# Weight chunks of 1 MB: 128 rows of 8 KB, or two blocks of 128 rows of 4 KB

## The chip, the cores and the metric

The kernel runs on the eight cores of one Trainium2 chip. Each core is given its own inputs and makes its own part of the output; nothing is exchanged. The metric is the device time in microseconds (us) of the slowest core. Before the change the median of three runs is 448.38 us (448.27 to 450.36).

## The reference

One decoder layer over 256 tokens of width 2048, in float32. After an RMSNorm, one wide projection of 18 parts feeds two attention mixers; their gated outputs are projected up, merged under two sigmoid gates, projected out and added to the input. A second norm and a gate add a per-layer embedding.

```python
h = _rms(x, norm_g[i])
proj = h @ w_in[i]
(nq, nkc, nvc, nks, nvs, nkw, nvw, ng, nz,
 dq, dk, dv, iq, ik, iw, dz, mg_nsa, mg_dsa) = jnp.split(proj, split_points, axis=-1)
...
o_nsa = o_nsa * jax.nn.silu(nz)
...
o_dsa = o_dsa * jax.nn.silu(dz)
y = jax.nn.sigmoid(mg_nsa) * (o_nsa @ w_up_nsa[i]) + jax.nn.sigmoid(mg_dsa) * (o_dsa @ w_up_dsa[i])
x = x + y @ w_out[i]
x = x + (p[i] @ w_ple_proj[i]) * jax.nn.sigmoid(_rms(x, ple_norm_g[i]) @ w_ple_gate[i])
```

The weights outweigh everything else: one core reads 147 MB, nearly all of it weights, each used once.

## The kernel before, in words

Cores work in pairs. A pair takes 64 of the 256 tokens; within the pair each core makes one half of the 2048 output columns. Both cores of a pair compute their own heads and keys from weights that the host has put in order for them.

All weights of a core come as one stream of chunks, in the order of the list `BLOCKS` (line 63): `small`, the projections (`iq`, `nq`, `kc`, ... `mg3`), the up projections (`un0` to `ud1`), `out0` and `out1`, `ple`, and the gate (`ga`, `gb`). The host lays each chunk out as it will lie on the chip. A full chunk is 1 MB: 128 partitions with `CHUNK` = 2048 floats (8 KB) each, in DRAM 128 rows of 8 KB one after the other. `_chunks` and `compress` make these layouts. `small` has rows of 6.5 KB. The gate's chunks are column stretches of one array whose rows are 64 KB long; eight have pieces of 6 KB, then three of 4 KB and two of 2 KB.

On the chip the chunks pass through `ring`, which has `RING` = 11 slots of 1 MB. SyncE (SP) issues every load, in stream order, after four loads of the input x (line 277, rows of 4 KB). Ahead of chunk c it waits until chunk c - 11 has been used (line 281), then issues one transfer into slot c mod 11 (line 283); the landing raises that slot's semaphore. No other queue loads weights. ScalarE's queue brings a few small tables at the start.

TensorE takes the chunks in the same order. `own` (line 868) multiplies the core's 64 tokens, held as the stationary side, by the chunk. `every` (lines 887 to 889) multiplies all 256 tokens for the key blocks `kc`, `ks`, `dk` and `kw`, in three products with rounded high and low parts; ScalarE makes the high part of such a chunk (line 409) and VectorE the low part (line 704). `compress` (line 903) handles `c1` and `c2`. When the last matmul of a chunk is done it raises `chunk_used`, on which SP waits. In between, TensorE does the attention's own small matmuls; the norms, softmaxes and gates run on the other engines.

The change touches the source's layout and the transfer at line 283. It doesn't touch the order of the chunks, the ring, or any consumer: what lands in a slot is the same.

Of the kernel before, what the change touches and what calls it, by code (L numbers as in the profile page):

```python
# [25 lines left out]
P = 128  # L26
# [9 lines left out]
HID = 256  # L36
# [22 lines left out]


CHUNK = 4 * N

BLOCKS = [("small", 1), ("iq", 8), ("nq", 8), ("kc", 4), ("nz", 8), ("mg0", 8), ("ks", 4), ("c1", 4), ("c2", 4),
          ("dq", 8), ("dk", 4), ("dz", 8), ("kw", 4), ("mg1", 8), ("mg2", 8), ("mg3", 8),
# [7 lines left out]
RING = 11  # L72
# [28 lines left out]
def build(nc, x_t, vec_d, p_t, w2_d, w_small, w_common, w_out, w_gate, w_ple, out):  # L101
    ctx = ExitStack()

    def sb(name, shape, stack=None, dtype=F32):
        return (stack or ctx).enter_context(nc.sbuf_tensor(name, shape, dtype))

    def sem(name):
        return ctx.enter_context(nc.semaphore(name))

    with ctx:  # L110
        with ExitStack() as raw:
            ring = sb("ring", [P, RING, CHUNK], raw)

        w_lo = sb("w_lo", [P, RING, CHUNK], None, F32R)
        x_own = sb("x_own", [P, KD, OWN])
# [75 lines left out]
        with ExitStack() as early:  # L191
# [11 lines left out]
            work = sb("work", [P, T], early)  # L203
        w_hi = sb("w_hi", [P, HI, CHUNK], None, F32R)
        junk = sb("junk", [P, N])
# [25 lines left out]
        landed = [sem(f"landed{s}") for s in range(RING)]  # L231
# [26 lines left out]
        sources = {0: w_small}  # L258
# [15 lines left out]
        @block.sync  # L274
        def _(sp):
            for c in range(4):
                sp.dma_start(hT[:, 4 * c:4 * c + 4, :], x_t[c].rearrange("p (k t) -> p k t", t=T)).then_inc(x_in[c], 16)
            for c in range(N_CHUNKS):
                if c >= RING:

                    sp.wait_ge(chunk_used, c - RING + 1)
                src = sources[c]
                sp.dma_start(ring[:, c % RING, 0:src.shape[-1]], src).then_inc(landed[c % RING], 16)

            for n, name, half in ((0, "ga", 0), (0, "ga", 1), (1, "gb", 0)):
                cols = GATES[name][0]
                sp.wait_ge(out_ready, n + 1)
                sp.dma_start(out[:, half * N + cols.start:half * N + cols.stop],
                             g_t[half * OWN:(half + 1) * OWN, cols]).then_inc(stored, 16)
            sp.wait_ge(stored, 64)  # L290
# [88 lines left out]
        def _(act):  # L379
# [176 lines left out]
            for name, (cols, _) in GATES.items():  # L556
                act.wait_ge(chunk_used, END[name])
                s.activation(g_t[:, cols], acc[bank_of(name)][:, 0:cols.stop - cols.start], ACT.Tanh, scale=half_rstd[:, 0:1]).then_inc(g_tanh, 1)
# [6 lines left out]
        def _(dve):  # L565
# [266 lines left out]
            for n, (cols, _) in enumerate(GATES.values()):  # L832
                dve.wait_ge(g_tanh, n + 1)
                v.scalar_tensor_tensor(out=g_t[:, cols], in0=g_t[:, cols], scalar=1.0, in1=ple[:, cols], op0=ALU.add,
                                       op1=ALU.mult).then_inc(g_step, 1)
                dve.wait_ge(g_step, n + 1)
                v.tensor_tensor(g_t[:, cols], g_t[:, cols], x2[:, 0, cols], ALU.add).then_inc(out_ready, 1)
# [307 lines left out]
CORES = 8  # L1145


def _chunks(w, per):

    return w.reshape(-1, per, P, w.shape[1]).transpose(0, 2, 1, 3).reshape(-1, P, CHUNK)  # L1150


# [75 lines left out]
```

## Time and profile before

| what | value |
|---|---|
| median of three runs | 448.38 us (448.27 to 450.36) |
| span of the profiled execution, slowest core | 453.6 us |
| spans of all eight cores | 451.7 to 453.6 us |
| bytes moved by DMA on that core | 147.55 MB, mean 325 GB/s |
| TensorE matmul, weight load, VectorE, ScalarE, GpSimd busy | 81%, 42%, 25%, 19%, 4% |
| share of the main DMA queue | 96.7% of 16 engines' span |

The span is the time from the first to the last instruction of one profiled execution; the page gives no other time for it. Both the span and the runs are of the slowest core. The DMA share is the mean over a core's 16 DMA engines of the time in which they had a packet in hand; a packet that waits for memory counts as busy. So a high share doesn't tell how fast the engines could go; for that, bytes and packets must be set against time, size by size. A packet here is one contiguous piece, a row of a chunk; the packets under 512 B are mostly the updates of semaphores that close a transfer on each engine.

### The profile page before, as it was taken

Reading aid. Unit: us, or ns where it says so; the run is one execution under the profiler, and the core shown is the slowest. Engines: PE = TensorE matmul, PEld = TensorE weight load, DVE = VectorE, ACT = ScalarE, POOL = GpSimd, SP = SyncE. Lnnn points to the kernel's source line nnn. Section 1 sums busy time; section 2 is a strip of 40 time slices with the busy share of each in tenths; the row PEclk is TensorE's granted clock in tenths of the full one; section 3 lists DMA queues with packets and bytes.
Section 4 is the critical chain, followed back from the end, with each engine's and each line's share of the span. In section 5 each row is a group of like instructions: output and inputs, shape, how many; then the busy total and the mean of one; then the engine's idle time right before and its main releaser. Section 6 shows DMA issues by size and latency. Waiting matters only on the chain.

```text
span 453.6 us, 4685 instructions; the slowest of 8 cores (451.7 to 453.6 us)
## 1 busy us (share of the span) xinstructions
PE 369.7 (81%) x1965; PEld 188.5 (42%) x1965; DVE 111.2 (25%) x231; ACT 87.4 (19%) x151; POOL 18.6 (4%) x49
## 2 busy tenths in 40 slices
PE   0599995999948998749999999999966676686656
PEld 0594333873306852227736844434411212131223
DVE  3915116290003410034214313233101010010101
ACT  3604024310113121032134112332100000000000
POOL 3001000004000010001010010000000000000010
PEclk9999997999997998988999999999999899999999
DMA  7999999999999999999999999999999999999992
GB/s 207 326 337 335 333 341 332 334 328 334 333 342 337 332 334 332 339 336 337 339 338 333 337 332 339 329 338 334 337 338 337 331 341 331 340 334 332 335 313 95
DMA packets 21941, 147.55 MB, mean 325 GB/s; under 512 B 2592, under 2 KB 2976, under 8 KB 5408
## 3 DMA queue, kind: packets, MB, share of 16 engines
q1 hardware_dynamic: 21408, 146.84, 96.7%
q10 hardware_dynamic: 512, 0.42, 0.4%
q8 instruction: 15, 0.25, 0.2%
q14 instruction: 6, 0.05, 0.0%
HBM read 146.99 MB, written 0.26 MB: 325 GB/s over the span
## 4 chain that ended last, share of the span: by engine, by line
DMA 44%; PE 43%; DVE 4%; issue 4%; ACT 3%; SPq 1%; POOL 0%; DVEq 0%; ACTq 0%
DMA ring<-in_w_common 22%; PE acc L868 14%; PE acc L887 7%; DMA ring<-in_w_out 7%; DMA ring<-in_w_ple 7%; PE acc L889 7%; PE acc L888 7%; DMA ring<-in_w_gate 5%; PE acc L923 3%; DMA ring<-in_w_small 3%; DVE w_lo L704 2%; PE aux_s L1040 1%; ACT prob L525 1%; ACT w_hi L409 1%; PE acc L903 1%
## 5 line engine op out<-in xcount | busy, mean ns | idle before, releaser
L868 PE MATMUL acc<-ring,h_own 128*64 128x512 f32 x576 | 134.1, 607 | 9.4 <-DMA ring<-in_w_common 9.4
L868 PEld LDWEIGHTS acc<-ring,h_own 128*64 128x64 f32 x576 | 38.5, 138 | 84.1 <-issue 72.0
L887 PE MATMUL acc<-w_hi,hT_hi 128*128 128x512 f32 x128 | 53.6, 419 | 16.0 <-DVE w_lo L704 16.0
L704 DVE TENSOR_TENSOR w_lo<-ring,w_hi 128x2048 fp32r<-128x2048 f32 x16 | 36.6, 2292 | 67.4 <-ACT w_hi L409 67.4
L889 PE MATMUL acc<-w_lo,hT_hi 128*128 128x512 f32 x128 | 52.6, 411 | 0.0
L888 PE MATMUL acc<-w_hi,hT_lo 128*128 128x512 f32 x128 | 52.5, 410 | 0.0
L868 PE MATMUL acc<-ring,yT 128*64 128x512 f32 x128 | 31.0, 604 | 15.7 <-DMA ring<-in_w_out 15.5
L868 PE MATMUL acc<-ring,oT 128*64 128x512 f32 x128 | 32.2, 631 | 14.0 <-DMA ring<-in_w_common 14.0
L409 ACT ACTIVATE w_hi<-ring 128x2048 fp32r<-128x2048 f32 x16 | 30.5, 1915 | 67.2 <-PE acc L889 39.4
L887 PEld LDWEIGHTS acc<-w_hi,hT_hi 128*128 128x128 f32 x128 | 25.8, 201 | 25.1 <-issue 19.4
L888 PEld LDWEIGHTS acc<-w_hi,hT_lo 128*128 128x128 f32 x128 | 25.8, 202 | 5.6
L889 PEld LDWEIGHTS acc<-w_lo,hT_hi 128*128 128x128 f32 x128 | 25.6, 200 | 5.9
L923 PE MATMUL acc<-ring,hT 128*128 128x64 f32 x64 | 13.9, 422 | 16.4 <-DMA ring<-in_w_small 16.4
L868 PEld LDWEIGHTS acc<-ring,oT 128*64 128x64 f32 x128 | 8.6, 142 | 36.8 <-DMA ring<-in_w_common 20.8
L868 PEld LDWEIGHTS acc<-ring,yT 128*64 128x64 f32 x128 | 8.0, 136 | 36.0 <-DMA ring<-in_w_out 21.4
L868 PE MATMUL acc<-ring,x2T 128*64 128x384 f32 (+1 forms) x128 | 16.1, 387 | 6.8 <-DMA ring<-in_w_gate 6.6
L923 PEld LDWEIGHTS acc<-ring,hT 128*128 128x128 f32 x64 | 13.7, 332 | 16.4 <-DMA ring<-in_w_small 16.4
L800 DVE SCALAR_TENSOR_TENSOR mg_t<-mg_t,acc 128x512 f32<-128x512 f32 x4 | 2.8, 688 | 46.3 <-PE acc L868 46.3
L868 PEld LDWEIGHTS acc<-ring,x2T 128*64 128x64 f32 x128 | 7.5, 136 | 15.0 <-DMA ring<-in_w_gate 8.6
L388 ACT ACTIVATE yT<-aux_t 128x512 f32<-128x512 f32 x2 | 1.2, 597 | 52.2 <-PE aux_t L912 52.2
L811 DVE TENSOR_SCALAR x<-acc 128x512 f32<-128x512 f32 x2 | 1.4, 692 | 37.9 <-PE acc L868 37.9
L553 ACT ACTIVATE ple<-acc 128x512 f32<-128x512 f32 x1 | 0.6, 597 | 45.3 <-PE acc L868 45.3
(192 smaller groups left out, 246.8 us busy)
## 6 DMA issues: line engine op xcount, KB each, us to landing
ring<-in_w_common SPq DMA_DIRECT2D x112, 1024.0 KB, 24.3
ring<-in_w_out SPq DMA_DIRECT2D x16, 1024.0 KB, 32.1
ring<-in_w_gate SPq DMA_DIRECT2D x8, 768.0 KB, 29.0
hT<-in_x_t SPq DMA_DIRECT2D x4, 512.0 KB, 9.6
ring<-in_w_gate SPq DMA_DIRECT2D x3, 512.0 KB, 23.7
ring<-in_w_ple SPq DMA_DIRECT2D x1, 1024.0 KB, 31.8
ring<-in_w_small SPq DMA_DIRECT2D x1, 832.0 KB, 13.1
ring<-in_w_gate SPq DMA_DIRECT2D x2, 256.0 KB, 19.3
```

Of the source, the lines that this page charges most:

```text
L409: s.activation(w_hi[:, i % HI, :], ring[:, c % RING, :], ACT.Copy).then_inc(w_rounded, 1)
L525: s.activation(prob[:, br, :], prob[:, br, :], ACT.Exp, bias=neg_mx[:, br:br + 1], accum_out=rowsum[:, br + 1 if br < 2 else 3:br + 2 if b ...
L704: v.tensor_tensor(w_lo[:, slot, :], ring[:, slot, :], w_hi[:, i % HI, :].bitcast(F32), ALU.subtract).then_inc(w_split, 1)
L800: v.scalar_tensor_tensor(out=g, in0=g, scalar=1.0, in1=acc[b][:, :], op0=ALU.add, op1=ALU.mult).then_inc(acc_out[b], 1)
L811: v.tensor_scalar(x2[:, pr, :], acc[b][:, :], 0.5, None, ALU.mult).then_inc(x2_ready, 1)
L868: e = mm.matmul(o[half * OWN:(half + 1) * OWN, 0:width], src[:, kt, :], w[:, (2 * k + half) * width:(2 * k + half + 1) * width], start=(kt ...
L887: mm.matmul(o[t][:, :], high, w_hi[:, i % HI, cols], start=(kt == 0), stop=False)
L888: mm.matmul(o[t][:, :], low, w_hi[:, i % HI, cols], start=False, stop=False)
L889: e = mm.matmul(o[t][:, :], high, w_lo[:, slot, cols], start=False, stop=(kt == KD - 1))
L903: e = mm.matmul(o[tile * NBP:(tile + 1) * NBP, 0:HID], xf[:, kv, pos, :], w[:, k * HID:(k + 1) * HID], start=(pos < 4), stop=(pos >= CLEN ...
L923: mm.matmul(o[:, t * ID:(t + 1) * ID], hT[:, kt, t * P:(t + 1) * P], w[:, kt * SMALL:kt * SMALL + ID], start=(kt == 0), stop=(kt == KD - 1))
L1040: e = mm.matmul(aux[b][half * OWN:(half + 1) * OWN, out_cols], stationary[:, half * OWN:(half + 1) * OWN], moving[half], start=starts[0], ...
```

## The change

Each full chunk is laid out in DRAM as two blocks, one after the other: block 0 holds the first 4 KB of all 128 partitions, block 1 the second 4 KB. The load walks partition, then half, so that an engine moves 4 KB from block 0 and 4 KB from block 1, 512 KB further on, for each partition. The chunk still is one transfer into one slot. `small` and the gate's chunks stay as they are; the new test of `src.shape[0] == 2` tells the two kinds apart when the program is built.

```diff
+ROW = CHUNK // 2
...
-                src = sources[c]
-                sp.dma_start(ring[:, c % RING, 0:src.shape[-1]], src).then_inc(landed[c % RING], 16)
+                src, slot = sources[c], ring[:, c % RING, :]
+                if src.shape[0] == 2:
+                    sp.dma_start(slot.rearrange("p (h n) -> p h n", h=2),
+                                 src.rearrange("h p n -> p h n")).then_inc(landed[c % RING], 16)
+                else:
+                    sp.dma_start(slot[:, 0:src.shape[-1]], src).then_inc(landed[c % RING], 16)
...
+def _row_halves(chunks):
+
+    return np.ascontiguousarray(chunks.reshape(-1, P, 2, ROW).transpose(0, 2, 1, 3))
+
+
 def _chunks(w, per):
 
-    return w.reshape(-1, per, P, w.shape[1]).transpose(0, 2, 1, 3).reshape(-1, P, CHUNK)
+    return _row_halves(w.reshape(-1, per, P, w.shape[1]).transpose(0, 2, 1, 3).reshape(-1, P, CHUNK))
...
     def compress(w):
-        return np.asarray(w[0]).reshape(4, 8, P, HID).transpose(0, 2, 1, 3).reshape(4, P, CHUNK)
+        return _row_halves(np.asarray(w[0]).reshape(4, 8, P, HID).transpose(0, 2, 1, 3).reshape(4, P, CHUNK))
```

## Rows read from the trace of the kernel before

**Rows 1.** The page: the span, and DMA share (tenths) and rate in 40 slices.
```profile
span 453.6 us, 4685 instructions; the slowest of 8 cores (451.7 to 453.6 us)
...
DMA  7999999999999999999999999999999999999992
GB/s 207 326 337 335 333 341 332 334 328 334 333 342 337 332 334 332 339 336 337 339 338 333 337 332 339 329 338 334 337 338 337 331 341 331 340 334 332 335 313 95
```

**Rows 2.** The page: the chain that ended last, by engine and by line.
```profile
DMA 44%; PE 43%; DVE 4%; issue 4%; ACT 3%; SPq 1%; POOL 0%; DVEq 0%; ACTq 0%
DMA ring<-in_w_common 22%; PE acc L868 14%; PE acc L887 7%; DMA ring<-in_w_out 7%; DMA ring<-in_w_ple 7%; PE acc L889 7%; PE acc L888 7%; DMA ring<-in_w_gate 5%; PE acc L923 3%; DMA ring<-in_w_small 3%; DVE w_lo L704 2%; PE aux_s L1040 1%; ACT prob L525 1%; ACT w_hi L409 1%; PE acc L903 1%
```

**Rows 3.** DMA issues: count, KB each, median us to landing.
```profile
ring<-in_w_common SPq DMA_DIRECT2D x112, 1024.0 KB, 24.3
ring<-in_w_out SPq DMA_DIRECT2D x16, 1024.0 KB, 32.1
...
ring<-in_w_ple SPq DMA_DIRECT2D x1, 1024.0 KB, 31.8
```

**Rows 4.** DMA of core 5, 100 to 400 us; queue row: packets, MB, share.
```profile
DMA packets 13808, 100.65 MB, mean 336 GB/s; under 512 B 1533, under 2 KB 1533, under 8 KB 1533
...
q1 hardware_dynamic: 13794, 100.45, 99.6%
```

**Rows 5.** DMA of core 1, 444.2 to 445.3 and 447 to 448.25 us.
```profile
DMA packets 25, 0.09 MB, mean 78 GB/s; under 512 B 4, under 2 KB 4, under 8 KB 25
...
q1 hardware_dynamic: 25, 0.09, 19.2%
...
DMA packets 20, 0.03 MB, mean 28 GB/s; under 512 B 3, under 2 KB 3, under 8 KB 20
...
q1 hardware_dynamic: 20, 0.03, 7.3%
```

**Rows 6.** Windows, 100 to 400 us, cores 4 and 1; last number GB/s.
```profile
100.00:400.00 300.00, 251.88 (x1339) 122.02 (x1337) 59.76 (x118) 55.78 (x103) 11.16 (x19) 0.98 1.00 335
...
100.00:400.00 300.00, 254.77 (x1331) 123.27 (x1327) 58.83 (x116) 55.30 (x103) 11.13 (x19) 0.96 1.00 337
```

**Rows 7.** Windows, 423 to 435 us (gate chunks, 6 KB), cores 0 to 7.
```profile
423.00:435.00 12.00, 9.12 (x46) 3.30 (x46) 2.08 (x4) 0.60 (x1) 0.00 (x0) 1.00 1.00 337
...
423.00:435.00 12.00, 9.16 (x48) 3.40 (x46) 2.08 (x4) 0.77 (x2) 0.66 (x3) 1.00 1.01 336
...
423.00:435.00 12.00, 8.89 (x48) 3.40 (x46) 2.09 (x4) 0.77 (x2) 0.97 (x4) 1.00 1.01 341
...
423.00:435.00 12.00, 9.01 (x50) 3.41 (x46) 2.08 (x4) 0.77 (x2) 0.77 (x3) 1.00 1.01 343
...
423.00:435.00 12.00, 8.18 (x44) 3.26 (x44) 2.08 (x4) 0.77 (x2) 0.64 (x3) 1.00 0.99 335
...
423.00:435.00 12.00, 8.39 (x46) 3.40 (x46) 2.08 (x4) 0.77 (x2) 0.93 (x3) 1.00 1.00 325
...
423.00:435.00 12.00, 8.81 (x46) 3.40 (x46) 1.71 (x4) 0.77 (x2) 1.15 (x4) 1.00 0.99 329
...
423.00:435.00 12.00, 9.32 (x50) 3.75 (x52) 1.19 (x3) 0.77 (x2) 1.15 (x4) 1.00 1.01 338
```

**Rows 8.** DMA of core 5, 4 to 12 us (rows of x), the main queue.
```profile
q1 hardware_dynamic: 488, 1.82, 77.7%
```

**Rows 9.** Line 283, the issues by SP: duration in ns, min/median/max.
```profile
L283 SPq DMA_DIRECT2D ring<-in_w_common x112: 327/328/3343, 4.0 to 338.9; - x112
```

**Rows 10.** DMA of core 5, 95 to 103 and 222 to 230 us.
```profile
q1 hardware_dynamic: 361, 2.62, 98.1%
...
ring<-in_w_common SPq DMA_DIRECT2D x2, 1024.0 KB, 15.6
...
q1 hardware_dynamic: 381, 2.79, 100.3%
...
ring<-in_w_common SPq DMA_DIRECT2D x2, 1024.0 KB, 15.1
```

## The prediction

> **What bounds the kernel now.** I read the page's slices first. The DMA digits stand at 9 from the second slice to the one before the last, and GB/s stays between 326 and 342 until the last three [rows 1]. The chain of waits agrees: its largest share is DMA (44%), nearly all of it chunks landing in `ring`, and what it counts for PE (43%) is largely the matmuls that lie between two such landings, during which the stream goes on [rows 2]. A megabyte at 336 GB/s takes 3.12 us, and the eleven slots hold 34 us of it; the issues wait 24 to 32 us from issue to landing [rows 3], so the queue is never empty. The stream of weights sets the end, and a change to its packets is worth what it does to the rate of that stream, whatever the other engines do.
>
> Then I asked what one packet costs. Between 100 and 400 us core 5 moved 13794 packets on its main queue, 1533 of them under 512 B (the semaphore updates), so 12261 rows of 8 KB, at 99.6% of 16 engines [rows 4]. At the end of core 1's stream, where most engines are already done, there are two stretches with next to one size: 21 rows of 4 KB and 4 small packets take 19.2% of 16 x 1.1 us = 3.38 us; 17 rows of 2 KB and 3 small ones take 7.3% of 16 x 1.25 us = 1.46 us [rows 5]. With a fixed part f in every packet and d for 2 KB of data: 25f + 42d = 3.38 us and 20f + 17d = 1.46 us, so d = 75 ns and f = 9.3 ns. By this law an 8 KB packet that waits for nothing takes 9.3 + 4 x 74.9 = 309 ns. In mid-stream it took (0.996 x 16 x 300 us - 1533 x 9.3 ns) / 12261 = 389 ns. So 80 of 389 ns, a fifth, are waits that an engine by itself does not have. All eight cores show the same 335 to 337 GB/s in this stretch; the lowest and the highest of the eight are in [rows 6]. Packets that could run at 424 GB/s (16 x 8192 B / 309 ns) and are held to one number on every core look like a limit outside the DMA engines, which I take to be the memory that the cores share.
>
> **The change part by part.** 129 chunks of 1 MB (112 + 16 + 1, [rows 3]) go from 128 packets to 256 each: 16512 packets more, 1032 for each of 16 engines. Bytes, semaphores, issue count, the order of chunks, and the gate's, `small`'s and x's transfers stay.
>
> *The fixed part.* Were waits per byte to stay, each engine would need 1032 x 9.3 ns = 9.6 us more; on the scale of the runs (448.38 us of median against 453.6 us of span, the only time of the profiled execution that the page gives; factor 0.988) 9.5 us. Were the limit outside the engines, the 9 ns would come out of the 80 ns that they wait, and nothing is added. The gate chunks in 6 KB packets tell between these, roughly: per 8 KB they carry a third more fixed parts, 3.1 ns or 0.8%. Their rate between 423 and 435 us is 337, 336, 341, 343, 335, 325, 329 and 338 GB/s on the eight cores, mean 335.5, against 336.0 for 8 KB: 0.15% less, with a standard error near 2.1 GB/s (0.6%) [rows 6, 7]. This leans to "comes out of the waits". In proportion it would leave 0.15/0.8 x 9.5 = 1.8 us; I take half of that, 0.9 us, because a step of 0.15% lies within the spread.
>
> *The address pattern.* Each engine now alternates between two blocks 512 KB apart, 4 KB each time, where it read 8 KB in one piece. No row shows that pattern. From below, the best core of the 6 KB stretch: 343 against 336 GB/s [rows 7], 2.0% of the 402.6 us that 129 x 1.05 MB take at 336 GB/s, a gain of 8.2 us (8.1 scaled). From above, its worst: 325, 3.4%, a loss of 13.5 us scaled. Much farther off lie the 4 KB rows of x at the start: 1.82 MB for 77.7% of 16 x 8 us [rows 8], 54.6 us of engine time per MB against 47.6 for 8 KB [rows 4], 15% or some 60 us for the whole stream. That stretch is shared with many tiny packets of another queue, so it is no measure of 4 KB rows alone. The 6 KB stretch is the nearest row, as it too has a changed pitch (64 KB between rows) and full load; its mean says zero, and zero is my value.
>
> The Trainium skill, "DMA: Bandwidth & Descriptors", section "Latency and other measured facts", speaks against the change: copies whose rows lie a large power of two apart lose rate, 207 against 214 GB/s at 512 KiB. By that figure the sum would be 3.3% of the stream, an estimate of 13 us. The 6 KB stretch, with 64 KB between rows, shows no mean loss (335.5); 512 KB is in no run here.
>
> *Issuing.* SP's issue of a chunk takes 327 to 328 ns, and up to 3343 ns where the queue is full [rows 9]. If the instruction grew in proportion to its packets it would take some 0.33 us more; it is hidden, since the next chunk is needed only after at least 15 us of queued data [rows 10]. With no cover it would be 129 x 0.33 = 43 us. From below nothing is gained, as SP never is what the stream waits for. After the last 8 KB chunk, 13 gate chunks follow unchanged, so the tail of the kernel keeps its length.
>
> Sum: 448.4 + 0.9 + 0 + 0 = 449.3 us.
>
> **The rivals.**
>
> *The fixed part shows in full (slower).* Place: each DMA engine, between packets of one queue. For it: engines are busy 99.6% of the time [rows 4], and a busy engine that gets more to do per byte should take longer. Against it: the 6 KB mean. It decides as soon as waits are set by the engine's own accesses rather than by the sum over cores. Price 9.5 us: 457.9. Half of it absorbed: 453.
>
> *Less waiting (faster).* Two shorter packets from two places may spread an engine's accesses, and a short packet passes a blocked place sooner; of 80 ns waited per 8 KB there is much to win. For it: the waits exist and differ from core to core in the 6 KB stretch by 5%. Against it: 6 KB packets win nothing in the mean. It decides if the rate that all cores share depends on the pattern. Price by the best core: 448.4 - 8.1 = 440.3. The Trainium skill gives in the same page, section "iDMA fabric — 4 AXI ports for 8 engines, asymmetric across TPBs", about 702 GB/s for two cores of one memory, each loading 1 MiB at a time in 4 KiB rows. That is 351 for each, over the 336 that this trace shows with 8 KB rows; as an estimate it would be 17 us less.
>
> *The two blocks collide (slower).* If the pieces 512 KB apart fall on the same part of the memory, each engine asks it twice in a row. Price by the worst core of the 6 KB stretch: 448.4 + 13.5 = 461.9. For it only that core; against it the mean.
>
> *The queue gets shallow (slower).* SP's issues begin to block where some ten chunks are in flight (32.1 us to landing for `out`, [rows 3]; the 3343 ns of [rows 9]). If that is a count of packets, only five chunks fit afterwards. Five in flight occur already: landing after 15.6 and 15.1 us, with 98.1% and 100.3% of engine time, 328 and 348 GB/s [rows 10]. If the poorer of the two held always, 1.5% of 402.6 us, 6 us: 454.4. The better one says nothing is lost.
>
> That the packets stay 8 KB I leave out: a row of a block is followed in DRAM by another partition's row, so no 8 KB piece exists.
>
> **How the numbers follow.** Chances: forecast (waits absorb it, 447 to 451) 0.41; fixed part shows 0.22; less waiting 0.24; collision 0.07; shallow queue 0.06. A measurement of this kernel tells 0.5%, 2.2 us, from no change. Faster by more: 0.22 of the "less waiting" case and 0.02 of the forecast's lower edge, 0.24. Slower by more: 0.20 of the fixed part, the collision's 0.07, 0.04 of the shallow queue and 0.04 of the forecast's upper edge, 0.35. Within: 0.41. Range 439 to 459: it takes in both ends of the fixed part and the faster case by the best core, and leaves out the collision, some 0.07 of a larger gain, and 0.03 above: 0.17.
>
> **What would show it.** Mid-stream GB/s of the changed kernel between 335 and 337 and a 4 KB packet near 194 ns: the forecast. 199 ns and 328 to 330 GB/s: the fixed part. Under 191 ns and 340 GB/s or more: less waiting. Over 200 ns: collision. Landing times near 16 us with DMA shares under 98%: the shallow queue. Landing times that halve with the share still at 99% would show the count of packets and that it costs nothing. I am wrong as a whole if the stream's rate moves by over 0.5% either way, or if DMA stops being what the matmuls wait for.

## The result, and the profile after

The changed kernel took 458.54 us (median of 4 runs, 457.50 to 459.64) against 449.37 us for the kernel before beside it. The ratio is 1.0194, 95% interval [1.0164, 1.0225]: slower by 9.2 us in the medians. This lies at the upper end of the range given, which was drawn wide enough to take in the rival "the fixed part shows in full" (457.9), and on that rival; the forecast itself, 449.3 and no change, missed. Some executions of any kernel on this chip are in a second, slower state; the times and ratios here and below leave them out.

The first rows are of the page after: span, DMA share, rate, packets, then the chain by engine, then the issues (count, KB, us to landing). They answer to [rows 1 to 3].

```profile
span 456.3 us, 4685 instructions; the slowest of 8 cores (454.8 to 456.3 us)
...
DMA  7999999999999999999999999999999999999994
GB/s 216 333 338 326 336 327 331 335 334 323 327 339 338 330 333 319 343 333 317 330 343 336 326 321 340 337 336 301 338 343 342 301 333 332 343 332 324 329 330 139
DMA packets 38453, 147.55 MB, mean 323 GB/s; under 512 B 2592, under 2 KB 2976, under 8 KB 38432
...
PE 53%; DMA 37%; issue 3%; DVE 3%; ACT 3%; SPq 1%; POOL 0%; DVEq 0%; ACTq 0%
...
ring<-in_w_common SPq DMA_DIRECT2D x112, 1024.0 KB, 22.1
ring<-in_w_out SPq DMA_DIRECT2D x16, 1024.0 KB, 22.8
```

The line of packets on the page before:

```profile
DMA packets 21941, 147.55 MB, mean 325 GB/s; under 512 B 2592, under 2 KB 2976, under 8 KB 5408
```

The packets rose by 16512, from 21941 to 38453, with the same bytes; the DMA digits stay at 9 in all slices but the first and the last, so the engines are kept as busy as before. The chain counts more for PE (53% against 43%), on a core whose mean granted clock was 0.92 (0.97 in the trace of before), but those are matmuls between landings while the stream goes on. Landing after 23 us instead of 32 in `out`, where the queue is full, says that fewer chunks are in flight.

This trace must not be set beside that of before in [rows 4], though. The profiled execution of before had a span of 453.6 us, longer than any timed run of that kernel beside the changed one took in whole (448.3 to 451.0). Set against it the stream from 100 to 400 us seems to lose 1.5% (331 against 336 GB/s, means of the eight cores), less than the 1.9% that the time grew by. So both kernels were profiled again on one chip.

### The profile page after: what moved, and what is told of

Same layout as the page of the kernel before. It is cut to its first block, busy times and chain, and to the rows that moved or that the text cites. A ratio compares the mean times of both kernels' runs of the same rounds, so it can differ in the third digit from the quotient of the medians.

```text
span 456.3 us, 4685 instructions; the slowest of 8 cores (454.8 to 456.3 us)
## 1 busy us (share of the span) xinstructions
PE 386.6 (85%) x1965; PEld 195.9 (43%) x1965; DVE 111.1 (24%) x231; ACT 87.2 (19%) x151; POOL 18.6 (4%) x49
## 2 busy tenths in 40 slices
DMA packets 38453, 147.55 MB, mean 323 GB/s; under 512 B 2592, under 2 KB 2976, under 8 KB 38432
## 4 chain that ended last, share of the span: by engine, by line
PE 53%; DMA 37%; issue 3%; DVE 3%; ACT 3%; SPq 1%; POOL 0%; DVEq 0%; ACTq 0%
PE acc L873 22%; DMA ring<-in_w_common 15%; DMA ring<-in_w_out 10%; PE acc L892 7%; PE acc L894 7%; PE acc L893 7%; DMA ring<-in_w_ple 5%; DMA ring<-in_w_gate 4%; PE acc L928 3%; DMA ring<-in_w_small 3%; PE acc L908 2%; PE aux_s L1045 1%; ACT prob L530 1%; DVE w_lo L709 1%; ACT w_hi L414 1%
## 5 line engine op out<-in xcount | busy, mean ns | idle before, releaser
L873 PE MATMUL acc<-ring,h_own 128*64 128x512 f32 x576 | 145.3, 653 | 1.5 <-DMA ring<-in_w_common 1.5
L873 PEld LDWEIGHTS acc<-ring,h_own 128*64 128x64 f32 x576 | 41.3, 146 | 83.6 <-issue 78.3
L892 PE MATMUL acc<-w_hi,hT_hi 128*128 128x512 f32 x128 | 55.0, 430 | 8.6 <-DVE w_lo L709 8.6
L894 PE MATMUL acc<-w_lo,hT_hi 128*128 128x512 f32 x128 | 54.1, 423 | 0.0
L893 PE MATMUL acc<-w_hi,hT_lo 128*128 128x512 f32 x128 | 53.9, 421 | 0.0
L873 PE MATMUL acc<-ring,oT 128*64 128x512 f32 x128 | 30.8, 603 | 16.3 <-DMA ring<-in_w_common 16.3
L892 PEld LDWEIGHTS acc<-w_hi,hT_hi 128*128 128x128 f32 x128 | 26.8, 210 | 18.1 <-issue 12.5
L893 PEld LDWEIGHTS acc<-w_hi,hT_lo 128*128 128x128 f32 x128 | 26.9, 211 | 5.5
L894 PEld LDWEIGHTS acc<-w_lo,hT_hi 128*128 128x128 f32 x128 | 26.7, 209 | 5.8
L873 PE MATMUL acc<-ring,x2T 128*64 128x384 f32 (+1 forms) x128 | 17.1, 402 | 4.4 <-DMA ring<-in_w_gate 4.2
```

The lines of the kernel that those rows point to most:

```text
L873: e = mm.matmul(o[half * OWN:(half + 1) * OWN, 0:width], src[:, kt, :], w[:, (2 * k + half) * width:(2 * k + half + 1) * width], start=(kt ...
L892: mm.matmul(o[t][:, :], high, w_hi[:, i % HI, cols], start=(kt == 0), stop=False)
L893: mm.matmul(o[t][:, :], low, w_hi[:, i % HI, cols], start=False, stop=False)
L894: e = mm.matmul(o[t][:, :], high, w_lo[:, slot, cols], start=False, stop=(kt == KD - 1))
```

## The experiments

**One chip, both kernels.** No edits; first before, then after.

> The kernel before, unchanged, for a trace from the same chip as the others of this call. All theories: no change, ratio 0.997 to 1.003. It gives the mid-stream packet time that the others are held against; the earlier trace of before had a span of 453.6 us, more than any run of that kernel took in the comparison (448.3 to 451.0), so its packets may have been slower than those of the timed runs.

> The changed kernel, unchanged. All theories: ratio near 1.019, about 9 us over before. Fixed part theory: the mean 4 KB packet exceeds half a mean 8 KB packet of the same chip by the full 4.6 ns (9.3 ns per pair of packets), so that the stream's rate falls by 2.3%; waits per byte are the same in both traces. Absorption theory (my forecast): waits per byte are lower in the changed kernel by what the fixed parts add.

Measured: before 448.33 us, ratio 0.9988 [0.9972, 1.0004]; after 457.11 us, ratio 1.0191 [1.0166, 1.0216]. The DMA of core 0 from 100 to 400 us, first of before, then of after:

```profile
DMA packets 14046, 102.38 MB, mean 341 GB/s; under 512 B 1560, under 2 KB 1560, under 8 KB 1560
...
q1 hardware_dynamic: 14032, 102.18, 99.6%
```

```profile
DMA packets 25853, 99.83 MB, mean 333 GB/s; under 512 B 1518, under 2 KB 1518, under 8 KB 25839
...
q1 hardware_dynamic: 25839, 99.62, 99.4%
```

The mean packet is worked out as in the prediction, with 9 ns for each small one. Before: (0.996 x 4800 us - 1560 x 9 ns) / 12472 = 382.2 ns for 8 KB. After: (0.994 x 4800 us - 1518 x 9 ns) / 24321 = 195.6 ns, 391.2 ns for two. The difference is 9.0 ns, one fixed part (9.3 ns from [rows 5]). Without waits the law gives 308.9 and 318.2 ns, so an 8 KB row waits 73.3 ns in one piece and 73.0 ns in two: nothing is absorbed. 1032 x 9.0 ns = 9.3 us; measured were 8.5 us here (against 448.65 us, the median of the kernel before beside all runs of this chip) and 9.2 us in the first comparison. On all eight cores the stream fell from 339 to 341 down to 332 to 333 GB/s. The granted clock isn't the cause: cores 0 to 3 had 0.97 to 0.98 in both traces, and their spans went from 444.0 to 445.6 us up to 453.3 to 455.1 us.

**The address pattern.** The same 4 KB packets from the same blocks, but block after block:

```diff
-                    sp.dma_start(slot.rearrange("p (h n) -> p h n", h=2),
-                                 src.rearrange("h p n -> p h n")).then_inc(landed[c % RING], 16)
+                    for half in range(2):
+                        sp.dma_start(slot[:, half * ROW:(half + 1) * ROW], src[half]).then_inc(landed[c % RING], 16)
...
-                pe.wait_ge(landed[c % RING], 16 * (c // RING + 1))
+                pe.wait_ge(landed[c % RING], lands[c])
```

(`lands` counts 32 for a chunk of two loads; ScalarE's wait is changed in the same way.)

> 4 KB packets as in the change, from the same two blocks, but one load for each block (block 0, then block 1), so that an engine's next packet lies 4 KB further on and not 512 KB away; one semaphore update more per engine and chunk (129 x 9 ns = 1.2 us). Fixed part theory: as the changed kernel or a little more, +9 to +11 us over before. Pattern theory (alternating between places 512 KB apart costs): back to within 2 us of before. Queue theory (fewer chunks in flight costs): as the changed kernel, +9 us.

Measured: 456.94 us, ratio 1.0181 [1.0156, 1.0206], as the change. Core 0, 100 to 400 us:

```profile
DMA packets 27441, 100.09 MB, mean 334 GB/s; under 512 B 3046, under 2 KB 3046, under 8 KB 27426
...
q1 hardware_dynamic: 27426, 99.87, 99.8%
```

The mean 4 KB packet is (0.998 x 4800 us - 3046 x 9 ns) / 24380 = 195.4 ns against 195.6. Alternating between places 512 KB apart shows neither a cost nor a gain, and the rival "the two blocks collide" falls, with what "less waiting" hoped of two places. (The two loads have one semaphore update more per engine and chunk, 129 x 9 ns = 1.2 us, so an effect of 1 or 2 us would not show here.)

**The queue.** 8 KB packets with at most seven chunks in flight:

```diff
+DEPTH = 7
...
+                if c >= DEPTH:
+                    sp.wait_ge(landed[(c - DEPTH) % RING], 16 * ((c - DEPTH) // RING + 1))
```

> 8 KB packets as before, but SP waits ahead of chunk c until chunk c-7 has landed, so that at most seven chunks are in flight, as the trace of the changed kernel shows (it has 7 where before had 10). Queue theory: slower by most of the 9 us, ratio 1.015 to 1.02. Fixed part and pattern theories: no change, ratio 0.997 to 1.004.

Measured: 448.55 us, ratio 0.9997 [0.9977, 1.0018]. A third of the queue is not missed. The issues of this kernel, then those of the changed kernel on the same chip (line, count, duration in ns min/median/max):

```profile
L286 SPq DMA_DIRECT2D ring<-in_w_common x112: 327/328/782, 3.9 to 343.2; - x112
```

```profile
L285 SPq DMA_DIRECT2D ring<-in_w_common x112: 367/2504/7804, 3.9 to 350.8; - x112
```

In the changed kernel SP spends its time inside the issue (median 2504 ns; 328 ns in [rows 9]), which I read as blocked until the queue takes the packets; the shortest issue takes 367 ns, 40 ns more. That is what the rival "the queue gets shallow" saw coming, and it costs nothing, since seven chunks suffice.

**More of the same.** Four blocks of 2 KB rows:

```diff
-ROW = CHUNK // 2
+ROW = CHUNK // 4
...
-                if src.shape[0] == 2:
-                    sp.dma_start(slot.rearrange("p (h n) -> p h n", h=2),
+                if src.shape[0] == 4:
+                    sp.dma_start(slot.rearrange("p (h n) -> p h n", h=4),
...
-    return np.ascontiguousarray(chunks.reshape(-1, P, 2, ROW).transpose(0, 2, 1, 3))
+    return np.ascontiguousarray(chunks.reshape(-1, P, 4, ROW).transpose(0, 2, 1, 3))
```

> The change taken further: four blocks of 128 rows of 2 KB for each full chunk, 2 KB packets. Fixed part theory: three more packets per 8 KB instead of one, 3 x 1032 x 9.3 ns = 28.8 us over before, ratio 1.064, and a mean packet near 84 + 74/4 = 102 to 103 ns as the waits per byte stay. Rival (the waits belong to a limit of all cores and give way once demand is lower): under 20 us, with waits per 8 KB well below the 74 ns of the first four traces. A third possibility: some four chunks in flight are too few, the DMA share falls under 98%, and the loss is over 32 us.

Measured: 475.16 us against 448.92, ratio 1.0589 [1.0568, 1.0610], 26.2 us of the 28.8. The slowest core, 100 to 400 us:

```profile
DMA packets 47885, 95.26 MB, mean 318 GB/s; under 512 B 1455, under 2 KB 1455, under 8 KB 47872
...
q1 hardware_dynamic: 47872, 95.07, 99.4%
```

(0.994 x 4800 us - 1455 x 9 ns) / 46417 = 102.5 ns a packet, 410.0 ns for 8 KB. The law without waits gives 336.8, so 73 ns are waited once more. From 8 to 4 to 2 KB the waits per byte don't move while the rate falls from 340 to 318 GB/s.

The traces keep the duration of each packet, and there the law and the waits can be seen apart. All cores, 100 to 400 us (before and after of one chip, then the kernel with 2 KB):

| packet | most frequent duration | mean | packets that wait | mean wait of these | wait per 8 KB |
|---|---|---|---|---|---|
| 8 KB | 309 ns | 382.5 ns | 30% | 241 ns | 73.5 ns |
| 4 KB | 159 ns | 196.2 ns | 17.5% | 213 ns | 74.4 ns |
| 2 KB | 84 ns | 102.3 ns | 8.2% | 223 ns | 73.1 ns |

(Counted as waiting: over 8 ns longer than the most frequent duration.) Most packets wait for nothing and take just what the law says, 9 ns and 75 ns for each 2 KB. The others wait some 210 to 240 ns each, and there are about as many of them per byte at every size: they come with the bytes, not with the packets.

**Packets without bytes.** 8 KB packets, and a load of 128 rows of 8 B behind each full chunk:

```diff
+                if src.shape[-1] == CHUNK:
+                    sp.dma_start(tiny[:, c, :], vec_d[:, 0:2]).then_inc(tiny_in, 16)
```

> 8 KB packets as before, and behind each full chunk one more load of 128 rows of 8 B into a tile that nothing reads: 8 packets and one semaphore update more per engine and chunk, with next to no bytes. Fixed part theory: 129 x 9 x 9.3 ns = 10.8 us over before if such a packet costs an engine no more than a semaphore update, ratio 1.024 (more if a tiny read takes longer), and the 8 KB packets keep their 383 ns. Rival (what costs is that the memory is read in shorter pieces, not the number of packets): within 2 us of before.

Measured: 465.90 us, ratio 1.0382 [1.0360, 1.0404], 17.0 us over before. Core 0, 100 to 400 us:

```profile
DMA packets 27104, 98.94 MB, mean 330 GB/s; under 512 B 15049, under 2 KB 15049, under 8 KB 15049
...
q1 hardware_dynamic: 27090, 98.75, 97.7%
```

So the count of packets costs time by itself, and the rival of this run (shorter reads are what costs) falls. The size was off: 17.0 us / (129 x 9) = 14.6 ns for each packet and not 9.3. The busy share fell from 99.6% to 97.7%, so a part of it is time in which engines had no packet in hand. An 8 KB packet took (0.977 x 4800 us - 15049 x 9 ns) / 12041 = 378.2 ns, 4 ns less than before: a little is given back by the waits. (In the single packets of this trace, too, a read of 8 B takes 9 ns and an 8 KB packet 378 ns.) Each tiny load is also one transfer more to issue and to close; why an engine idles around the tiny reads was not tried.

**The other way.** 124 chunks loaded as pairs in rows of 16 KB, which the host lays out as `w_pair`. The ring must have an even number of slots; ten at first, with its control.

```diff
-RING = 11
+RING = 10
+PAIRS = [*range(2, START["out0"] - 2, 2), *range(START["out0"] + 1, START["ple"] - 2, 2)]
...
+                if c - 1 in PAIRS:
+                    continue
+                last = c + 1 if c in PAIRS else c
+                if last >= RING:
+                    sp.wait_ge(chunk_used, last - RING + 1)
+                if c in PAIRS:
+                    sp.dma_start(ring[:, c % RING:c % RING + 2, :],
+                                 w_pair[PAIRS.index(c)].rearrange("p (k n) -> p k n", n=CHUNK)).then_inc(landed[c % RING], 16)
+                    continue
```

> The other way: 124 of the 129 full chunks are loaded in pairs, 128 rows of 16 KB lying in one piece in DRAM, into a ring of 10 slots. Fixed part theory: 124 x 64 / 16 = 496 packets fewer per engine, and 62 semaphore updates fewer, 558 x 9.3 ns = 5.2 us less than the kernel with 10 slots, ratio near 0.988, mean 16 KB packet near 2 x 383 - 9 = 757 ns. Rival (9 ns is a matter of packets of 4 KB and less): no change. It can fail for another reason: a pair needs two free slots and lands later, so that a stage may wait longer.

> The kernel before with 10 slots instead of 11, as the control of the kernel with pairs. Both theories: no change, ratio 0.997 to 1.004, as the trace of before has four or more chunks in flight at all times.

Measured: pairs 450.73 us, ratio 1.0029 [1.0006, 1.0052]; ten slots alone 450.63 us, ratio 1.0042 [1.0018, 1.0066]. The difference is too small to tell, and both are slower than with eleven slots. The window from 95 to 115 us on the slowest core of the pairs (busy times, then granted clock, DMA share, GB/s):

```profile
95.00:115.00 20.00, 20.00 (x83) 11.62 (x83) 8.95 (x28) 2.88 (x5) 2.59 (x4) 0.81 0.75 249
```

Here TensorE is busy throughout at a granted clock of 0.81, chunks are released late, and the queue runs dry: 75% and 249 GB/s. It is so on this core and its neighbour, core 4; the other six, at a clock of 1.00, draw 336 to 342 GB/s. It takes both, the clock and the ten slots: at 0.81 in the same window, ten slots without pairs draw 283 to 293 GB/s and the eleven of before (the trace of before above, cores 4 to 7) 331 to 347. So twelve slots, again with a control:

```diff
-RING = 10
+RING = 12
```

> Pairs of chunks in 16 KB packets again, now with 12 ring slots, since with 10 the queue ran low between 95 and 115 us (DMA share 94%). In the trace with 10 slots a mean 16 KB packet took 764 ns where twice an 8 KB packet is 766, so the 9 ns saved were waited instead. Theory A (the gain is absorbed: the cores together draw no more than some 340 GB/s each): equal to the kernel with 12 slots within 0.5%, and to before. Theory B (the fixed part counts upwards too, and the low queue hid it): 4 to 5 us less than with 12 slots.

> The kernel before with 12 slots instead of 11, as the control of the pairs with 12. With 10 slots it was 0.4% slower than with 11, and its queue ran low near 100 and 250 us. Both theories: at most 1 us faster than before, ratio 0.997 to 1.001.

Measured: pairs 446.10 us, ratio to before 0.9935 [0.9918, 0.9953]; twelve slots alone 448.37 us, ratio 0.9985 [0.9965, 1.0005]. The pairs beat both kernels, by 3.0 us over before, and by 2.3 us over their control: neither theory's number, but between. DMA of core 0, 100 to 400 us, first the pairs, then the control:

```profile
DMA packets 7159, 102.18 MB, mean 341 GB/s; under 512 B 793, under 2 KB 793, under 8 KB 793
...
q1 hardware_dynamic: 7145, 101.98, 99.5%
```

```profile
DMA packets 14009, 102.14 MB, mean 340 GB/s; under 512 B 1553, under 2 KB 1553, under 8 KB 1553
...
q1 hardware_dynamic: 13995, 101.93, 99.5%
```

With half the packets the same 4776 us of engine time moved the same bytes on this core. Over the eight cores the rates are 341 to 343 (mean 342.1) against 340 to 341 (mean 340.1), 0.6%, about the gain in time. The fixed parts saved would have given 5.2 us. In the single packets of all cores most of that was waited instead: without waits a 16 KB packet takes 611 ns against 618 for two of 8 KB, 7 ns less, but in the mean 764 ns against 765. By that, 0.1% of the gain comes from the packets' time and 0.15% from half as many semaphore updates; most of the rest is a higher busy share (99.9% against 99.6%), whose cause was not tried. Upwards, the absorption that I forecast downwards does happen.

**Where the waits come from.** `DEPTH = 1` and `DEPTH = 2` in the edit of the queue.

> 8 KB packets, but a chunk is issued only when the one before it has landed, so that all cores ask for less (an estimate from an issue of 0.33 us, a landing and 2.5 to 3 us of transfer per chunk: 200 to 250 GB/s each) and the kernel takes 550 to 700 us. If the 74 ns that a mean 8 KB packet waits come from the other cores' traffic, a mean packet falls to 310 to 340 ns. If they belong to each engine's own reads whatever the others do, it stays near 383 ns.

> 8 KB packets with at most two chunks in flight, a milder cut of the demand than one in flight: an estimate of 290 to 330 GB/s. If waits come from the other cores' traffic, the mean packet lies between 383 ns and that of one in flight, near 350 ns; if they belong to each engine's own reads, 383 ns.

Measured: 720.56 and 502.24 us, one run each. Core 0, 100 to 400 us, one in flight, then two:

```profile
DMA packets 8640, 62.98 MB, mean 210 GB/s; under 512 B 960, under 2 KB 960, under 8 KB 960
...
q1 hardware_dynamic: 8630, 62.84, 59.8%
```

```profile
DMA packets 12678, 92.42 MB, mean 308 GB/s; under 512 B 1407, under 2 KB 1407, under 8 KB 1407
...
q1 hardware_dynamic: 12664, 92.22, 94.3%
```

A mean packet takes (0.598 x 4800 us - 960 x 9 ns) / 7670 = 373 ns with one chunk in flight and (0.943 x 4800 us - 1407 x 9 ns) / 11257 = 401 ns with two. With 38% less demand on average nearly all of the wait is still there (64 of 73 ns), and with 10% less there is more of it (92 ns). Neither theory says that. It speaks against waits that are only what is left over when a fixed sum for all cores is shared out. It doesn't settle it: both kernels load in bursts, so that the load while they run isn't lower in the way that its mean is; where the waits arise stays open.

## Why the prediction was right or wrong

*That the stream sets the end* held: DMA digits of 9 in all slices but the first and the last, and with 4 KB and 2 KB rows the time moved as the packets' time did.

*The cost of a packet* held to a few per cent. 9.3 ns, from 45 packets at the very end of one core's stream [rows 5], came back as 9.0 ns between means of some 12000 and 24000 packets; 84, 159 and 309 ns without waits are the most frequent durations of 2, 4 and 8 KB packets.

*The fixed part* is the step that failed: that the engines' waits would make room for it. Its term stood at 0.9 us, and 9.2 us were measured. By my own last sign (the stream's rate moves by over 0.5%) I was wrong as a whole: it fell by 2.4% on one chip, from 340.4 to 332.4 GB/s in the mean of the cores. That the time lies within the range is no merit of the mechanism; the rival's price was inside it. I had the full price, 9.5 us, and gave it 0.22. Two readings misled me. First, [rows 7]: the 6 KB stretch had to show 0.8%, and its mean had a standard error of 0.6%. It could not tell the cases apart, and I let it choose. Taken whole, the 8192 packets of 6 KB in that trace have 393 ns per 8 KB against 388 ns for 8 KB packets, which leans to the full price; but the mean 8 KB packet itself varies from one stretch of 14 us to the next by as much as the 3.1 ns looked for (standard deviation 3 ns). Second, [rows 6]: one rate on all eight cores looked like a limit outside the engines. Eight cores that do the same with the same waits per byte show one rate too. The comparison that tells the two apart is how the waits per byte change when something else changes, and [rows 5] gave no more than their absence at the very end. In the runs they stayed at 73 to 74 ns for 8 KB, 4 KB and 2 KB.

*The address pattern* at zero held, to 1 or 2 us. The Trainium skill's rule of the large power of two ("DMA: Bandwidth & Descriptors", section "Latency and other measured facts") speaks of a pitch of all rows; 512 KB between two pieces cost nothing here, 456.94 us in order against 457.11 us alternating.

*Less waiting* fell: the rate went down. The 702 GB/s for two cores that the Trainium skill states for 1 MiB loads in 4 KiB rows (same page, section "iDMA fabric — 4 AXI ports for 8 engines, asymmetric across TPBs") is 351 for each; with all eight cores at work this kernel draws 332 to 333 in that form, and the measurement decides.

*The issue and the queue*: that nothing follows held. Issues block, and landing times fall to 22 us, not near 16: the queue holds about seven chunks (22.7 us at 3.15 us each), so its limit isn't simply the count of packets that would leave five. The shortest issue grew by 40 ns and not by 0.33 us.

*The marks* I gave did not decide by themselves: 196.6 ns in the first trace of the changed kernel and 195.6 ns in the second (329 to 332 and 332 to 333 GB/s) stand between the forecast's 194 ns and the rival's 199 ns. Only a before of the same chip, at 382 and not 389 ns, makes them speak.

## What to carry to other kernels

Where DMA engines are busy all the time, count packets: each costs an engine its fixed part, here 9 ns, and waits that a mean packet has on top need not shrink to make room for it. Halving 8 KB rows cost 1.9%, quartering them 5.9%, and joining them to 16 KB won 0.65% together with one more ring slot, little of it in the packets' own time. The Trainium skill, "Perfetto Trace Analysis", section "DMA Optimizations", advises batching small transfers into larger ones, with 2 KB to 4 or 8 KB as its example; for the rows within a transfer these runs agree (475.16 us with 2 KB, 457.11 with 4 KB, 448.33 with 8 KB). Before an effect of 1% is read from two traces, take both on one chip, and before a stretch is used as a judge, set its spread against the effect it has to show.

## What the runs showed of the hardware that was not expected

Some 30% of the 8 KB packets carry all of the waits, 241 ns each in the mean, and the waits go with the bytes: 73 to 74 ns per 8 KB in pieces of 8, 4 or 2 KB. They don't follow the mean demand: 73 ns for 8 KB at 340 GB/s, 64 ns at 210 and 92 ns at 308 GB/s. A tiny read of 8 B between large ones costs 14.6 ns of time for each engine, more than its own fixed part. How far the queue runs ahead goes down with the size of its packets, from 32 us to landing in `out` with 8 KB [rows 3] to 23 us with 4 KB and 17 us with 2 KB, and with 4 KB an issue instruction of SP lasts up to 7.8 us.
